# Forget-gate halves as stacked pieces, joined into their tiles, with the squares on VectorE

## The diff under test

`ff1` and `fb1` become four pieces, `ff10`, `ff11`, `fb10`, `fb11`, in banks 0, 1, 0, 1. Each piece is copied and joined into half of the gate tile (`Pf` or `Pb`), and the sigmoids read that tile. The next user of a bank now waits for the join of the piece in it. The plain square of the mixer's output (`hs`) moves from ScalarE to VectorE, and `squares_lo(0)` goes ahead of `gated_q(1)`.

```diff
-    gate_units(1)
+    for name, c in (("ff1", 1536), ("fb1", 2560)):
+        for i in range(2):
+            U[f"{name}{i}"] = cols(w2, c + 256 * i, 256, 8)
...
 ## tensor(e)
         mixer(0, 10)
-        unit("ff1", 0, HA, 0, None, v_evac.on("hq10"))
+        piece("ff10", HA, 0, None, v_evac.on("hq10"))
         mixer(0, 11)
-        unit("ff1", 1, HA, 0)
-        unit("fb1", 0, HA, 1, None, v_evac.on("hq11"))
+        piece("ff11", HA, 1, None, v_evac.on("hq11"))
+        piece("fb10", HA, 0, None, v_evac.on("ff10"))
...
         mm.then_inc(*pe_sum.up("spatial"))
-        unit("fb1", 1, HA, 1)
-        linear("zg1", HA, 0, None, a_mix.on(("sig", 1, 0)))
-        linear("gb0", HA, 1, None, a_mix.on(("sig", 1, 1)), lambda i: mixer(1, 1 + i))
+        piece("fb11", HA, 1, None, v_evac.on("ff11"))
+        linear("zg1", HA, 0, None, v_evac.on("fb10"))
+        linear("gb0", HA, 1, None, v_evac.on("fb11"), lambda i: mixer(1, 1 + i))
...
 ## scalar(e)
-                e.activation(hs[:, prs[j], :], ho[:, prs[j], :], ACT.Square)
                 e.activation(hs_hi[:, prs[j], :], ho[:, prs[j], :], ACT.Square).then_inc(*a_mix.up(("hs", i, j)))
...
         def half_sigmoids(i, j):
             k_, g_ = ((kf, Pf), (kb, Pb))[j]
-            if i == 0:
-                z_ = g_[:, :, :]
-                e.wait_ge(*v_evac.on(("ff0", "fb0")[j]))
-            else:
-                z_ = wide(banks[j][:, :])
-                e.wait_ge(*whole(("ff1", "fb1")[j]))
+            z_ = g_[:, :, :]
+            e.wait_ge(*v_evac.on((("ff0", "fb0"), ("ff11", "fb11"))[i][j]))
...
-        hi(U["ff1"][0][0] + 2)
+        hi(U["ff10"][0][0] + 2)
+        second_half("ff10", 0, Pf[:, 0:2, :])
         mix_out(0)
-        hi(U["ff1"][1][0] + 2)
-        hi(U["fb1"][0][0] + 2)
+        hi(U["ff11"][0][0] + 2)
+        second_half("ff11", 1, Pf[:, 2:4, :])
+        hi(U["fb10"][0][0] + 2)
         half_sigmoids(1, 0)
         half_keys(1, 0)
-        hi(U["fb1"][1][0] + 2)
+        second_half("fb10", 0, Pb[:, 0:2, :])
+        hi(U["fb11"][0][0] + 2)
+        second_half("fb11", 1, Pb[:, 2:4, :])
         half_sigmoids(1, 1)
         half_keys(1, 1)
...
 ## vector(e)
         def squares_lo(i):
             for j in range(2):
+                e.wait_ge(*a_mix.on(("ho", i, j)))
+                e.tensor_tensor(hs[:, prs[j], :], ho[:, prs[j], :], ho[:, prs[j], :], ALU.mult).then_inc(
+                    *v_mix.up(("square", i, j)))
+                e.wait_ge(*v_mix.on(("square", i, j)))
                 e.wait_ge(*a_mix.on(("hs", i, j)))
                 e.tensor_tensor(hs_lo[:, prs[j], :], hs[:, prs[j], :], hs_hi[:, prs[j], :].bitcast(F32),
                                 ALU.subtract).then_inc(*v_mix.up(("hs lo", i, j)))
...
+        squares_lo(0)
         gated_q(1)
-        squares_lo(0)
...
-                lo(U["ff1"][0][0] + 2)
+                lo(U["ff10"][0][0] + 2)
+        joined("ff10", 0, Pf[:, 0:2, :], Pf[:, 0:2, :])
         mix_out(0)
-        lo(U["ff1"][1][0] + 2)
-        lo(U["fb1"][0][0] + 2)
+        lo(U["ff11"][0][0] + 2)
+        joined("ff11", 1, Pf[:, 2:4, :], Pf[:, 2:4, :])
+        lo(U["fb10"][0][0] + 2)
         half_gate(1, 0)
...
-        lo(U["fb1"][1][0] + 2)
+        joined("fb10", 0, Pb[:, 0:2, :], Pb[:, 0:2, :])
+        lo(U["fb11"][0][0] + 2)
+        joined("fb11", 1, Pb[:, 2:4, :], Pb[:, 2:4, :])
...
```

More of the change, by code:

```diff
@@ L517, in sync @@
         fetch_for("ff0", "fb0", "hq0", "zv", "zu", "zi0", "zi1", "zg0", "hq10", "hq11")
-        fetch_for("ff1", "fb1", "zg1", "gb0", "gb1", "wb0", "wb1", "ga0", "ga10", "ga11")
+        fetch_for("ff10", "ff11", "fb10", "fb11", "zg1", "gb0", "gb1", "wb0", "wb1", "ga0", "ga10", "ga11")
         for k in range(2):
```

## What the kernel has to compute

```python
z = h @ w_in                        # zq, zf_f, zf_b, zi, zg, zu, zv, ga, gb
q = silu(zq)
f = lb + (1 - lb) * sigmoid(zf)     # for each direction
logf = log(max(f, tiny))
k = (1 - lb) * sigmoid(-zf)
o = hgrn2(q, k_f, v, logf_f) + reversed(hgrn2(reversed q, k_b, v, logf_b))
o = rms_norm(o per head) * hg_norm * silu(zg)
b_out = gelu(zu) * (w_s @ layer_norm(gelu(zv)) + b_s)
merged = sigmoid(ga) * (o @ w_a) + sigmoid(gb) * (b_out @ w_b)
```

## Where the time went without the edit

| | before |
|---|---|
| median time | 1025.82 us |
| the profiled execution | 1026.11 us, span 1024.0 us |
| PE busy | 1016.8 us (99%) |
| PE weight loads | 908.6 us (89%) |
| DVE busy | 770.1 us (75%) |
| ACT busy | 617.8 us (60%) |
| chain that ended last | PE 92%, DVE 4%, ACT 2%, issue 1% |
| granted TensorE clock | 9 in every slice (tenths, 9 is 90% or more) |

### Its profile

One profiled execution on the slowest core, in us unless ns is written; L12 is line 12 of the kernel. 1 busy time (PEld: TensorE's weight loads), 2 busy tenths in 40 slices (PEclk: granted clock), 3 DMA queues, 4 the chain that ended last, 5 costly groups with the idle time before them and its releaser, 6 DMA issues.

```text
span 1024.0 us, 16917 instructions
## 1 busy us (share of the span) xinstructions
PE 1016.8 (99%) x7186; PEld 908.6 (89%) x7186; DVE 770.1 (75%) x935; ACT 617.8 (60%) x752; POOL 4.7 (0%) x9
## 2 busy tenths in 40 slices
PE   9999999999999999999999999999999999999998
PEld 8998877888888888888899979999998888888887
DVE  5787865678666787776578898699958987776466
ACT  6765566437463565454557986699665665455343
POOL 1000000000000000000000000000000000000000
PEclk9999999999999999999999999999999999999999
DMA  8975454755535586565555656255444575654641
GB/s 293 284 232 168 137 185 127 249 167 193 178 123 164 164 258 189 182 194 176 185 185 164 180 159 199 83 178 194 127 164 154 170 233 182 198 195 143 227 156 42
DMA packets 154779, 183.79 MB, mean 179 GB/s; under 512 B 14148, under 2 KB 118704, under 8 KB 154448
## 3 DMA queue, kind: packets, MB, share of 16 engines
q1 hardware_dynamic: 154344, 181.45, 55.9%
q10 hardware_dynamic: 360, 1.25, 0.3%
HBM read 180.40 MB, written 2.29 MB: 178 GB/s over the span
## 4 chain that ended last, share of the span: by engine, by line
PE 92%; DVE 4%; ACT 2%; issue 1%; DVEq 0%; ACTq 0%
PE ps L605 30%; PE ps L659 16%; PE ps L612 16%; PE ps L570 15%; PE ps L721 3%; PE ps L1248 2%; PE ps L727 2%; DVE wlo L1994 1%; PE ps L1104 1%; PE ps L866 1%; PE ps L627 1%; ACT whi L1315 1%; PE ps L837 1%; PE ps L669 1%; PE ps L896 1%
## 5 line engine op out<-in xcount | busy, mean ns | idle before, releaser
L1994 DVE TENSOR_TENSOR wlo<-raw,whi 128x2048 fp32r<-128x2048 f32 (+3 forms) x170 | 378.2, 2228 | 112.2 <-ACT whi L1315 111.7
L1315 ACT ACTIVATE whi<-raw 128x2048 fp32r<-128x2048 f32 (+1 forms) x167 | 310.6, 1865 | 72.7 <-PE ps L612 38.5
L605 PE MATMUL ps<-ha,whi 128*128 128x512 f32 x864 | 208.0, 393 | 0.0
L605 PEld LDWEIGHTS ps<-ha,whi 128*128 128x128 f32 x864 | 158.9, 188 | 31.4 <-issue 0.2
L570 PE MATMUL ps<-ha,whi 128*128 128x256 f32 x816 | 149.1, 285 | 0.5 <-DVE wlo L1994 0.5
L570 PEld LDWEIGHTS ps<-ha,whi 128*128 128x128 f32 x816 | 127.2, 192 | 2.1 <-DVE wlo L1994 1.4
L570 PE MATMUL ps<-ha,wlo 128*128 128x256 f32 x408 | 115.4, 283 | 0.0
L612 PEld LDWEIGHTS ps<-ha,wlo 128*128 128x128 f32 x864 | 110.8, 191 | 4.2
L612 PE MATMUL ps<-ha,wlo 128*128 128x256 f32 x864 | 112.1, 283 | 0.0
L659 PE MATMUL ps<-whi,ha 128*128 128x512 f32 x320 | 100.4, 395 | 0.0
L605 PE MATMUL ps<-pr,whi 128*128 128x512 f32 x330 | 81.7, 391 | 0.0
(11 more groups left out here) (440 smaller groups left out, 1567.7 us busy)
## 6 DMA issues: line engine op xcount, KB each, us to landing
raw<-in_w_in SPq DMA_DIRECT2D x54, 1024.0 KB, 5.3
raw<-in_w_ffn_gate SPq DMA_DIRECT2D x11, 1024.0 KB, 5.2
raw<-in_w_ffn_up SPq DMA_DIRECT2D x11, 1024.0 KB, 5.1
raw<-in_w_gate SPq DMA_DIRECT2D x11, 1024.0 KB, 5.3
raw<-in_w_up SPq DMA_DIRECT2D x11, 1024.0 KB, 5.2
raw<-in_w_xkv SPq DMA_DIRECT2D x8, 1024.0 KB, 5.1
raw<-in_w_ffn_down SPq DMA_DIRECT2D x8, 1024.0 KB, 4.7
raw<-in_w_down SPq DMA_DIRECT2D x8, 1024.0 KB, 4.8
```

The source lines that it names most:

```text
L605: e.matmul(banks[s][:, at_:at_ + 512], wh[:, kk, c], H[2][:, :, k, :], start=k == 0, stop=False, skip_group_check=True)
L1315: e.activation(h, r, ACT.Copy).then_inc(*hi_done.up(n))
L1994: e.tensor_tensor(l, r, h.bitcast(F32), ALU.subtract).then_inc(*lo_done.up(n))
```

## Forecast, written ahead of the run

The prediction took TensorE to bound the stretch up to the mixer's scores, then a slackless ScalarE-VectorE chain behind late joins. It summed 4.8 - 0.6 = +4.2 us to 1030.0 us, 8 times in 10 between 1028.2 and 1031.4.

## Timing with the edit

The edit hardly moved the run time (+0.45%).

The changed kernel takes 1030.68 us (median of 6 runs, 1030.2 to 1031.18) against 1025.97 us (6 runs): a ratio of 1.0045, 95% interval 1.0036 to 1.0055. The time lies within the predicted range, 0.7 us above the predicted 1030.0 us. The profiled execution took 1030.72 us, with a span of 1028.9 us, 4.9 us more than before.

What follows compares the result with a forecast made beforehand.

Steps and rivals of the forecast that it cites:

- TensorE's own saving, put at 1 us for four pieces in place of four units: Up to the mixer's scores: pieces of 5.6 us replace units of 5.8 us, saving TensorE about 1 us.
- The stall ahead of the gate projection zg1, put at some 2 us: zg1, its bank free at 671 us before, waits for fb10's join until about 673: some 2 us of idle TensorE.
- The backward sigmoids near 676 us, +4.8 us: After zg1's second low part (2.2 us) and fb11's join (0.6 us), sigmoids start near 676 us, not at 671.2.
- Both of the next scores 4.8 us late: At the mixer's scores: mixer(1, 1) and (1, 2) come about 4.8 us later, and full TensorE cannot catch up.
- No slack behind the sigmoids: Keys, logarithms, first exponentials and product with q form one ScalarE-VectorE chain; TensorE already waited 0.19 us for its end.
- The squares give back 0.6 us in the second half of the heads: In the second half, squares off ScalarE bring VectorE's next low part forward and give back about 0.6 us.
- fb11's unchanged start: Squares save ScalarE 1.1 us, half a microsecond before ff11's join; fb11 starts near 665 us, like fb1's second unit before.
- The sum: Whole kernel: 4.8 us of delay less 0.6 us given back makes +4.2 us.
- The strongest way to the other side: Joins reached early enough that zg1 and backward sigmoids keep their times; savings of 1 and 0.6 us remain: 1024.3 us.

## Review

### Why the time rose by 4.7 us, and where the prediction was right or wrong

The main cause: with `ff1` and `fb1` as four pieces, the backward sigmoids of the mixer's second half no longer read a bank of sums directly. They wait for the last piece to be copied by ScalarE and added (joined) by VectorE, and this join stands in VectorE's list behind the forward gate arithmetic, two spatial additions, another join and a weight unit's low part (2.28 us of subtraction, by which VectorE readies the weights that ScalarE has rounded to a high part). The sigmoids start at 676.15 us where they had started at 671.21, 4.94 us later: 1.31 us until the copy is there, 2.91 us until VectorE comes to the join, and 0.72 us for the join and the step back to ScalarE. Everything behind them is one chain without slack, so the scores that end it are issued at 700.19 us where it had been 695.18, 5.01 us later. From there TensorE is full to the end and keeps the delay.

What shows it is how the delay goes with the place of the joins. The table has the start of the backward sigmoids and the issue of the scores against the kernel before, both counted from the same matmuls at 635 us, and the time against the kernel before in the same comparison:

| | sigmoids | scores | time |
|---|---|---|---|
| squares on VectorE alone | -0.69 us | -0.69 us | -1.4 us |
| the change, both late copies and joins moved forward | +2.30 us | +2.39 us | +2.1 us |
| the change, only fb10's copy and join moved forward | +4.82 us | +4.92 us | +4.5 us |
| the change | +4.94 us | +5.01 us | +4.7 us |
| the pieces alone | +5.84 us | +5.94 us | +6.2 us |

Scores follow sigmoids within 0.1 us in all five. The last 72 matmuls of the kernel are 0.45 to 0.54 us less late than the scores in the three traces with the squares on VectorE that have no later delay, and 0.02 us less late with the pieces alone: that is what the squares give in the second half of the heads. (With both joins moved, the sigmoids and scores are from a long execution and the time is the median of six runs. Four of them lay at +1.8 to +2.1 us. The other two, one of which was profiled, were some 2.5 us longer; the profiled one was held at 788 us by a weight load, far behind the change, and TensorE's clock fell to its lower level behind that wait.)

- **TensorE's own saving, put at 1 us for four pieces in place of four units.** Right in size at first, but it never reached the end. The first three pieces took 5.66, 5.55 and 5.65 us where units had taken about 5.8, and TensorE reached the spatial products at 662.00 us instead of 662.56. It then waited 1.4 us for ff11's join. fb11 began at 665.35 us, the old second unit of fb1 at 665.07; the forecast that it would start at about the same time, near 665 us, held.
- **The stall ahead of the gate projection zg1, put at some 2 us.** It measured 2.2 us, and zg1 began at 673.37 us where 673 had been forecast. The step was right and is not a term of the sum: with fb10 copied and joined early this stall vanished and the kernel still took 1030.37 us, since TensorE only met the late chain further down (1.4 us at a low part, 0.8 us at the first scores).
- **The backward sigmoids near 676 us, +4.8 us.** They began at 676.15 us. The term was 4.8 and measured 4.94 at the sigmoids, 5.01 at the scores. A little of this is luck: the steps named (672.4 us, two joins of 0.6 and a low part of 2.2) add up to 675.8 us, and rounding up to 676 covered most of the 0.25 us by which VectorE's list ran later than before.
- **Both of the next scores 4.8 us late.** Right for one of them. The first, mixer(1, 1), came only 2.6 us later (691.00 against 688.36 us), hardly more than the 2.5 us that TensorE was late at zg1; the second, mixer(1, 2), came 5.01 us later, and this one carries the loss.
- **No slack behind the sigmoids.** Right: keys, a high part, the table load, six logarithms, another high part and its low part ran one behind the other on ScalarE and VectorE, and the first matmul behind them waited 1.8 us for the low part. The scores then waited 0.6 us more for the product with q, which ended at 700.08 us.
- **The squares give back 0.6 us in the second half of the heads.** The two traces give about 0.45 us: the last 72 matmuls begin 4.56 us later than before, the scores 5.01 us. In all, the squares are worth 1.4 us alone and 1.5 us under the pieces; what they give in the first half had been counted in the sum only as fb11's unchanged start.
- **The sum.** +4.2 us forecast, +4.7 us measured. The delay of the chain was 0.2 us larger than its term and the second half's return 0.15 us smaller; the two traces together give 5.01 - 0.45 = 4.56 us, and the last 0.15 us is between these two executions and the medians.
- **The strongest way to the other side, 1024.3 us if the joins came early enough.** The best order tried, with both late copies and joins forward, still took 2.1 us more than before. There fb11's join was done at 671.84 us, and the sigmoids came at 672.76 us, when ScalarE was through with the high part ahead of them. No run moved that high part behind them.

More work on VectorE is not the cause. Squares on it made the kernel before faster (1024.42 us). Of the 4.7 us, 2.6 us went away by order alone, with every copy and join kept.

The Trainium skill, in "VectorE: DVE Perf Modes", section "Mode 2×_2P — use both read ports for one tensor", says that a one-source operation can use both read ports and that `tensor_tensor` can't. This trace agrees: 128x1024 float32 took 0.69 us as `TENSOR_SCALAR` and 1.21 to 1.23 us as `TENSOR_TENSOR`. The joins are of the second kind, and still their 0.68 us is small beside the 2.9 us for which the last one had its operands ready (at 672.52 us) and waited its turn (675.43 us).

### What to carry to other kernels

A split that saves matmul time but hands its result over by an addition on another engine moves the handover into that engine's list. Count the entries ahead of it there, not its own duration: here the readers of a join of 0.68 us started 4.9 us late, 2.9 us of it in that list. And before you remove a visible stall, ask what the chain behind it waits for: taking away TensorE's 2.2 us at zg1 changed the time by 0.2 us, while moving the copy and the join that fed the sigmoids as well brought the gain to 2.6 us.

### What the runs showed of the hardware

A switch of the activation tables costs 1.28 us here and no more. In the changed kernel the high part ends at 681.75 us, the load runs from 681.77 us, and the first logarithm starts at 683.06 us. The Trainium skill, in "ScalarE: Activation LUTs", section "What ACT_TABLE_LOAD costs", has about 1283 ns for the load, which agrees, and 1380 ns of drain beside it, of which this row shows nothing:

```profile
679.85 1.90 ACT L1317 ACTIVATE whi<-raw 128x2048 fp32r<-128x2048 f32 x1
681.77 1.28 ACT L1335 ACT_TABLE_LOAD   x1
683.06 1.15 ACT L1754 ACTIVATE pf<-pf,sc 128x1024 f32<-128x1024 f32 x1
```

The waits of 2.2, 1.8 and 1.4 us left TensorE's granted clock at 1.00, its upper level of 2.4 GHz, between 600 and 1000 us of the changed kernel, so no clock is in the 4.7 us. In two other traces a wait was followed by a clock of 0.50, the lower level of 1.2 GHz: a wait of 2.04 us with the pieces alone, and one of 1.97 us in the long execution with both joins moved. Both were shorter than the 2.2 us of the changed kernel, so the length of the wait alone does not say whether the clock falls. The clock was at 0.50 for about 3 us each time. It stretched 16 matmuls of 512 columns from 3.93 to 5.52 us in the first, where it cost nothing at the sigmoids, and cost some 1.2 us in the second.
